# A two-layer decoder step on one core: three engines' programs written out per layer, and no preparation behind the last layer

**Trace summary.** The page is one execution under the profiler, slowest core; times in us unless marked ns, Lnnn a source line. Parts: engine busy times, 40 slices in busy tenths (PEclk is TensorE's granted clock), DMA queues, the critical chain, the costliest instruction groups (busy, mean ns, idle before and its releaser), DMA issues.

```text
span 1646.7 us, 34355 instructions
## 1 busy us (share of the span) xinstructions
PE 1613.5 (98%) x13085; PEld 1532.6 (93%) x13085; DVE 939.5 (57%) x1234; ACT 815.4 (50%) x1075; POOL 215.5 (13%) x350
## 2 busy tenths in 40 slices
PE   7999999999999999999999999999999999999996
PEld 7999999998678999999999999999977889999995
DVE  5555556665555566555555555657555546755555
ACT  6766345444545454444476653544445444544343
POOL 1000020322332010000000000113234300100000
PEclk9999999999999999999999999999999999999997
DMA  7554566766786465555555545777667855555552
GB/s 230 165 170 155 155 217 214 266 214 211 260 272 216 141 192 166 163 170 164 169 179 165 166 146 187 243 229 233 221 228 252 276 156 179 182 163 161 164 163 90
DMA packets 253548, 316.78 MB, mean 192 GB/s; under 512 B 12952, under 2 KB 229232, under 8 KB 253424
## 3 DMA queue, kind: packets, MB, share of 16 engines
q1 hardware_dynamic: 225008, 225.87, 44.4%
q0 software_dynamic: 25632, 83.91, 14.9%
q10 hardware_dynamic: 2784, 5.39, 1.0%
HBM read 309.35 MB, written 5.77 MB: 191 GB/s over the span
## 4 chain that ended last, share of the span: by engine, by line
PE 92%; DVE 3%; issue 2%; ACT 2%; DMA 1%; POOL 0%; POOLq 0%; DVEq 0%; ACTq 0%; SPq 0%
PE res L468 45%; PE res L549 17%; PE res L488 15%; PE bank L562 7%; PE bank L650 2%; PE sums L824 1%; PE bank L768 1%; ACT whi L934 1%; PE sums L511 1%; PE bank L576 0%; PE bank L657 0%; ACT soft L1213 0%; DVE stat L1697 0%; POOL work L1903 0%; PE bank L788 0%
## 5 line engine op out<-in xcount | busy, mean ns | idle before, releaser
L1309 DVE TENSOR_TENSOR wlo<-wraw,whi 128x1024 fp32r<-128x1024 f32 (+1 forms) x452 | 522.4, 1175 | 398.9 <-ACT whi L934 398.2
L934 ACT ACTIVATE whi<-wraw 128x1024 fp32r<-128x1024 f32 (+1 forms) x452 | 443.7, 994 | 273.8 <-PE res L549 143.8
L468 PE MATMUL res<-norm_hi,whi 128*128 128x288 f32 x1632 | 485.5, 298 | 4.5 <-DVE wlo L1309 4.5
L468 PE MATMUL res<-norm_lo,whi 128*128 128x288 f32 x1632 | 482.3, 296 | 0.0
L468 PE MATMUL res<-norm_hi,wlo 128*128 128x288 f32 x1632 | 480.7, 295 | 0.0
L468 PEld LDWEIGHTS res<-norm_hi,whi 128*128 128x128 f32 x1632 | 306.7, 188 | 5.2 <-issue 4.7
L468 PEld LDWEIGHTS res<-norm_hi,wlo 128*128 128x128 f32 x1632 | 308.2, 189 | 0.0
L468 PEld LDWEIGHTS res<-norm_lo,whi 128*128 128x128 f32 x1632 | 307.3, 188 | 0.2
L549 PE MATMUL res<-h_hi,whi 128*128 128x288 f32 x704 | 208.7, 296 | 0.0
L549 PE MATMUL res<-h_lo,whi 128*128 128x288 f32 x704 | 207.7, 295 | 0.0
L549 PE MATMUL res<-h_hi,wlo 128*128 128x288 f32 x704 | 207.1, 294 | 0.0
(11 more groups left out here) (211 smaller groups left out, 2160.2 us busy)
## 6 DMA issues: line engine op xcount, KB each, us to landing
wraw<-in_ffn_w SPq DMA_DIRECT2D x244, 512.0 KB, 4.1
wraw<-in_w_in SPq DMA_DIRECT2D x96, 512.0 KB, 4.8
page<-in_cache_k POOLq DMA_DIRECT2D x128, 256.0 KB, 4.7
page<-in_cache_v POOLq DMA_DIRECT2D x128, 256.0 KB, 4.6
wraw<-in_ffn_w SPq DMA_DIRECT2D x32, 384.0 KB, 3.1
wraw<-in_w_mem_kv SPq DMA_DIRECT2D x16, 512.0 KB, 3.5
page<-in_cache_mem_k POOLq DMA_DIRECT2D x32, 256.0 KB, 4.8
page<-in_cache_mem_v POOLq DMA_DIRECT2D x32, 256.0 KB, 3.4
```

The source lines that it names most:

```text
L468: mm = pe.matmul(res[:, 2 * s + c, 0:n], w_, m_, start=h == 0 and k == 0 and i == 0, stop=h == 1 and k == kh - 1 and i == 2)
L934: act.activation(whi[u][:, 0:kh, :], wraw[u][:, 0:kh, :], ACT.Copy).then_inc(hi_done[u], 1)
L1309: dve.tensor_tensor(wlo[u][:, 0:kh, :], wraw[u][:, 0:kh, :], whi[u][:, 0:kh, :].bitcast(F32), ALU.subtract)\
```

**Old kernel.**

| | us |
|---|---|
| median of 3 runs | 1648.97 (1648.94 to 1649.47) |
| profiled execution, its own time | 1648.38 |
| its span | 1646.7 |
| TensorE (PE) busy | 1613.5 (98%) |
| VectorE (DVE) busy | 939.5 (57%) |
| ScalarE (ACT) busy | 815.4 (50%) |
| GpSimd (POOL) busy | 215.5 (13%) |

**Reference program.**

```python
def layer(x, l, pos, mem_k, mem_v, past_k, past_v):
    x = x + 0.5 * swiglu(rms_norm(x, ffn1_norm[l]), ffn1_w1[l], ffn1_w3[l], ffn1_w2[l])
    mixed, k_new, v_new, sgu_v = token_mixing(rms_norm(x, mix_norm[l]), ...)   # gMLP gate, block-sparse
    x = x + mixed                                                              # and memory attention
    x = x + 0.5 * swiglu(rms_norm(x, ffn2_norm[l]), ffn2_w1[l], ffn2_w3[l], ffn2_w2[l])
    return x, k_new, v_new, sgu_v

for l in range(DEPTH):
    mk, mv = memory_kv(mem_prompt, mem_norm[l], w_mem_kv[l])
    h, k_n, v_n, _ = layer(h, l, pos_p, mk, mv, None, None)
y_prompt = rms_norm(h, final_norm)
```

**Change tried.** The outer loop of ScalarE, VectorE and SyncE becomes a Python loop, so that both layers' instructions stand in the program and the layer's number is a constant; the inner loops stay. In the last layer, ScalarE and VectorE no longer make the split of a further layer's input (`split_high`, `split_low`) nor of its first pair of weight tiles (`hi`, `lo`, four tiles), and SyncE does not load that pair (before, it loaded layer 0's again). TensorE's and GpSimd's programs are the same.

```diff
--- before.py
+++ after.py
@@ -1040,8 +1040,7 @@
             square(i)
         act.dma_start(cst[:, C_SWAP:C_ALL], A["const"][:, C_SWAP:C_ALL]).then_inc(ld_rest, 16)
 
-        with repeat(act, DEPTH, {cur: PAIRS, r[0]: RES, r[1]: RES, nsum: SUMS, nf: 4, soft_n: HEADS,
-                                 silu_n: 2 * UP, xr: 8}) as L:
+        for L in range(DEPTH):
             def layer_gain(base):
                 return lambda k: ds(L * 8 + (base + k), 1)
 
@@ -1277,7 +1276,7 @@
                         square(2 * p + s)
                     return f
                 pair(FULL, None, finished(1), finished(0))
-            ffn(FULL, layer_gain(G_FFN1 + 8))
+            ffn(FULL if L + 1 < DEPTH else None, layer_gain(G_FFN1 + 8) if L + 1 < DEPTH else None)
         deviation()
         for t in range(3):
             m = P if t < 2 else NS
@@ -1432,8 +1431,7 @@
                     split_low(g, lambda k: slice(G_FFN1 + k, G_FFN1 + k + 1))
             lo(s, h, 8, 0)
 
-        with repeat(dve, DEPTH, {cur: PAIRS, r[0]: RES, r[1]: RES, nsum: SUMS, nrm: 12, hcnt: 2 * UP,
-                                 step_n: STEPS, silu_n: 2 * UP, xr: 8}) as L:
+        for L in range(DEPTH):
             def layer_gain(base):
                 return lambda k: ds(L * 8 + (base + k), 1)
             def memory(turn):
@@ -1826,7 +1824,7 @@
         sp.dma_start(xrow[1][:], A["x_prompt"][0, P:2 * P, :]).then_inc(ld_x[1], 16)
         sp.dma_start(xrow[2][0:NS, :], A["x_sample"].rearrange("b t d -> (b t) d")).then_inc(ld_x[2], 16)
         first_pair(0, "ffn1_w1", "ffn1_w3")
-        with repeat(sp, DEPTH, {pair: PAIRS}) as L:
+        for L in range(DEPTH):
             for t in range(2):
                 sp.dma_start(mrow[:, t, :], A["mem_prompt"][0, t * P:(t + 1) * P, :]).then_inc(ld_mem, 16)
             ffn(L, "ffn1_w1", "ffn1_w3", "ffn1_w2")
@@ -1870,7 +1868,8 @@
                 load(t % 2, wt["w_o"][L][:, :, t * W:(t + 1) * W], 8)
             first_pair(L, "ffn2_w1", "ffn2_w3")
             ffn(L, "ffn2_w1", "ffn2_w3", "ffn2_w2")
-            first_pair(L * -1 + 1, "ffn1_w1", "ffn1_w3")
+            if L + 1 < DEPTH:
+                first_pair(L + 1, "ffn1_w1", "ffn1_w3")
         sp.wait_ge(out_mem, DEPTH * 32)
         sp.wait_ge(out_k, DEPTH * 32)
         sp.wait_ge(out_v, DEPTH * 32 + 16)
```

**After the run.** Run time stayed within half a per cent, down by 0.24%.

| | before | after |
|---|---|---|
| median of 21 runs each, us | 1649.47 (1648.34 to 1651.63) | 1645.8 (1644.16 to 1648.16) |
| ratio | | 0.9976, 95% interval 0.997 to 0.9982 |
| profiled execution: its own time, span, us | 1648.38, 1646.7 | 1646.73, 1644.5 |
| VectorE, ScalarE busy, us | 939.5, 815.4 | 929.9, 808.2 |

The changed kernel is about 4.0 us faster by the ratio (0.0024 x 1649.47), within 3.0 to 4.9 us. The two profiled spans differ by 2.2 us only, as executions of one kernel spread over several us: 21 runs of the kernel before gave 1648.34 to 1651.63 us, and its profiled one, at 1648.38, is among the shortest.

A forecast was written before the change was run, and what follows sets the result against it. TensorE was taken to bound the kernel almost everywhere, busy 98% of the span. From 1648.97 us, about 1.0 us in the mixing parts and 0.85 us at the end were subtracted, giving 1647.1 us, range 1644.0 to 1649.2.

The forecast's parts named there:

- the prediction's likeliest case: Whole kernel: 1647.1 us, in the class within 0.2%, which was given chance 0.73.
- the sum: Whole kernel: 1648.97 less 1.0 us in the mixing parts and 0.85 us at the end, about 1647.1 us.
- the favoured class: Whole kernel: time within 0.2% of before, chance 0.73, against 0.2 for faster and 0.07 for slower.
- TensorE bounds the kernel, and the FFN gains nothing: Whole kernel: TensorE is busy 98% of the span, full from 825 to 1036 us; other engines' work there is hidden.
- The mixing term: Mixing parts of both layers: fewer register operations let VectorE and ScalarE follow sooner, about 1 us of 9.3 us TensorE idle.
- The bound on that side: Opposite case to the slower one: all waits for VectorE and ScalarE gone, about 1642 us.
- The end, 0.85 us: Behind the last layer: without two unread ScalarE activations (0.87 us) ahead of the last square, about 0.85 us goes.
- The low parts: Split's low half at the end: dropping it saves nothing, as VectorE's reciprocal waited another 1.89 us for the deviation.
- The unused weight tiles and their loads save nothing: Last layer's unread weight tiles: dropping them was said to save nothing more.
- SyncE's program was no matter: SyncE's register sums or constants: hidden behind TensorE almost everywhere; no saving of its own in the forecast.
- The fear of longer programs: Once per part, instruction loads hold VectorE or ScalarE up a microsecond or two: about 1653 us; chance of slower 0.07.

**Why the time fell further than the prediction's likeliest case.**

The change was forecast to save 1.85 us and to end at 1647.1 us (range 1644.0 to 1649.2). It measured 1645.8 us, ratio 0.9976 (0.997 to 0.9982), and 0.9979 (0.997 to 0.9988) on another occasion: 3.5 to 4.0 us, about twice the sum. The range held it, but the favoured class (within 0.2%, chance 0.73) did not hold it; 0.24% is on its outside, with the bound of 0.2% inside both intervals.

**The main cause.** About two thirds of the gain come from writing out the programs of VectorE and ScalarE: with all three programs written out and the last preparation kept, the kernel took 1646.97 us against 1649.79, ratio 0.9985 (0.9976 to 0.9994), 2.5 us (1.0 to 4.0). The traces show where. TensorE waits 1.1 us less for VectorE and ScalarE in the mixing parts, 0.33 us less for two weight tiles in the FFNs and 0.25 to 0.62 us less around one page of cached values. For the wait at the softmax the cause was followed from row to row: a register operation that VectorE ran after one operation had ended and before the next began is gone, and the 0.19 us that this gives reach TensorE's wait. What the dropped preparation adds is the difference between that ratio and the changed kernel's 0.9979 and 0.9976, 1.0 to 1.5 us, with wide intervals; the traces put it at 0.9 us (from the start of the last FFN matmul to the end 21.55 against 20.66 us), or 1.1 us with the last transposes equally long.

**TensorE bounds the kernel, and the FFN gains nothing: nearly right.** The profile shows TensorE busy for the whole of 825 to 1036 us before and after. But the starts of its matmuls show two short halts for weight tiles, 0.10 us at 45 us and 0.23 us at 849 us, that are gone in all four traces with the three programs written out. The prediction took a stretch with 100% busy time for one that can give nothing.

**The mixing term, 1.0 us, was about half of what it should be.** It was put at about 1 us of an idle time of 9.3 us (9.2 us without rounding), which became 7.4 us. The mechanism was named rightly: in a chain of short VectorE operations, one started 0.22 us after its predecessor's end before, with a register operation in the gap, and 0.04 us after, without it (404.36 - 404.14, 405.35 - 405.31). Such a delay is carried along the chain to the softmax, at whose end TensorE waits: 0.78 us became 0.55 us in each layer with VectorE's program alone changed, and stayed at 0.76 and 0.78 with ScalarE's alone. ScalarE gave its part through the key copies, 1.14 to 1.06 us. Together the waits on engines fell by 1.1 us, and a wait for a page of cached values by a further 0.6 to 0.7 us, in all five traces with VectorE's program written out; as matmuls on pages just ahead of it took longer in most of them, 0.25 to 0.62 us of it was kept with all three programs written out. This last part was not in the sum at all, which named only waits for VectorE and ScalarE. The term was priced as a share of TensorE's idle time, when the idle spots of 0.22 us between VectorE's dependent instructions in the trace of before could have been read and followed to the waits. The bound on that side, 1642 us with all waits for VectorE and ScalarE gone, does not follow either: in the mixing parts of the kernel before they are 7.5 us, which with the end's 0.85 us gives 1640.6.

**The end, 0.85 us, was sized right as far as it went, and left out a neighbour.** The low parts were said to save nothing, because VectorE's reciprocal waits anyway; but they hold up GpSimd as well. Two ScalarE activations that nobody reads stood ahead of the last square. From the update of x to the square it took 1.76 us before and 0.79 after: 0.87 us for the activations, and 0.10 us by which ScalarE now follows VectorE more closely. Left out was the low half of the same split on VectorE, which ran from 1627.85 to 1628.80 us, into GpSimd's addition that began at 1628.42 and is on the path: 1.63 us with it, 1.40 without. The Trainium skill, "SBUF — State Buffer", section "SBUF: two separate sides", says that VectorE with two SBUF inputs and GpSimd reading SBUF lock one shared port pair against each other for a whole instruction. The traces agree: with the weight tiles kept, VectorE's subtraction that began inside the addition is recorded at 1.58 us instead of 1.23, and ends 1.08 us after the addition does. Some 0.2 us more are the clock's. The sum of squares took 2.26 us before at a granted clock of 0.50 (1.2 GHz) throughout; in the changed kernel it began 0.20 us before the clock fell from 1.00 to 0.50, its mean over the sum was 0.55, and it took 2.06 us. This is not sure to repeat: with the unused weight tiles kept, it began as soon after the last FFN matmul (4.29 against 4.28 us), but the clock had already fallen, and it took 2.26 us.

**The unused weight tiles and their loads save nothing: right.** With them put back the kernel took 1646.38 us, ratio 0.9978, against 1646.58 us, ratio 0.9979, without.

**SyncE's program was no matter: right as far as the traces show.** The prediction gave it no part of its own. Written out alone, it gave 0.9995 (0.9986 to 1.0004), and TensorE's waits for other engines were unchanged to 0.02 us.

**The fear of longer programs did not come true.** The rival was that loading the written-out instructions would hold an engine up and cost 4 us. The pages of the two profiles show less loading, not more. Before:

```profile
q14 instruction: 51, 0.42, 0.1%
```

and after (packets, MB, share of 16 engines):

```profile
q8 instruction: 73, 1.20, 0.3%
q14 instruction: 29, 0.24, 0.0%
```

The Trainium skill, "Runtime: NRT & Kernel Launch", section "Instruction fetch mechanics", says that a long straight program is streamed in, with the cost of a block mostly hidden, and that it is a taken branch out of the loaded window that waits for a fetch. That agrees with the smaller load of q14, which is 45, 45 and 42 packets with VectorE's, ScalarE's or SyncE's loop alone written out. No stall at the outer loop's jump reached TensorE in either trace: it is busy without a gap at 825 us, where the layers meet.

Open stays how much of the page wait's fall belongs to which engine: with ScalarE's program alone written out the wait was 0.60 us, shorter than with all three, though the matmuls on pages just ahead of it took 0.65 us longer. Nor do the runs say where each tenth of the 2.5 us lies: the four traces with all three programs written out gain 1.3 to 2.2 us between the first and the last FFN matmul against one trace of the kernel before, which was itself a short execution.

**What to carry to other kernels.**

A hardware loop over layers is cheap where its engine runs ahead of the bottleneck, and costs where short dependent operations of that engine lead up to a wait of the bottleneck. The number of register operations says little, as most are hidden behind the operation before them: look for idle spots of 0.1 to 0.3 us between two instructions of one engine that nothing else ends, and follow the chain to the wait. Where matmul ends are modelled, a stretch with 100% busy time can still hold short halts: compare the distances between the starts. When work is dropped at the end of a kernel, count all that stood ahead of the last instructions or beside them, not only on the engine of the longest row: a neighbour's work on VectorE can stretch GpSimd's. For gains of a few tenths of a per cent, follow one instruction of the bottleneck through several traces: here the waits on engines in the mixing parts repeated to 0.02 us while times spread by several us. And set a wait that became shorter against the work just ahead of it.

**What the runs showed of the hardware.**

- At one place VectorE's next instruction started 0.22 us after the end of its predecessor with a register operation in the gap, and 0.04 us without; the profile puts this idle time down to the engine itself ("<-DVE stat"). Most register operations cost nothing: of 347 gaps that lost some, 321 had them end before VectorE's previous operation did, and none of those became shorter by 0.08 us or more; of the other 26, 16 became shorter by 0.09 to 0.20 us.
- One wait for a transfer of pages was set by the timing of the engines, and repeated to 0.05 us in five traces (1.03 to 1.08 us), while others came and went: reads of pages took 1.0 us longer at 1336 us in one trace of eight.
- GpSimd's addition took 1.63 us when it began inside a VectorE operation with two inputs in SBUF, and 1.40 us alone; a VectorE subtraction begun inside the addition took 1.58 us instead of 1.23.
- The granted clock fell from 1.00 to 0.50 between 2.7 and 4.6 us after the start of the last FFN matmul in the eight traces, so the same sum of squares took 2.06 to 2.26 us.
- The instruction queue q14 moved 0.42 MB with the layer loop and 0.24 MB with both layers written out for VectorE, ScalarE and SyncE.
